# A projection by seven block products in place of eight

## The chip, the cores and the metric

The kernel runs on one core of one Trainium2 chip. The metric is the device time of one execution in microseconds (us). The engines are TensorE (PE), VectorE (DVE), ScalarE (ACT), GpSimd (POOL) and SyncE (SP), which issues DMAs.

## The reference

One hybrid decoder layer on 2048 tokens of 1024 features. The part that the change touches is the projection `u = h @ w_in` and what is done with its columns:

```python
mod = c @ w_ada[l] + b_ada[l]
shift, scale, gate = jnp.split(mod, 3, axis=-1)
h = rms_norm(x, norm_g[l]) * (1.0 + scale[:, None, :]) + shift[:, None, :]
u = h @ w_in[l]
(m_q, m_k, m_v, m_o, m_z, m_i, m_f,
 f_q, f_k, f_v, f_z, f_f) = jnp.split(u, SPLIT_IDX, axis=-1)
qk = jax.nn.silu(causal_depthwise_conv(jnp.concatenate([m_q, m_k], axis=-1), conv_w[l], conv_b[l]))
fq = rms_norm(f_q.reshape(B, S, F_HEADS, F_DH), fox_qnorm_g[l])
fk = rms_norm(f_k.reshape(B, S, F_HEADS, F_DH), fox_knorm_g[l])
...
y_m = head_layer_norm(h_m, mlstm_norm_g[l]) * jax.nn.silu(m_z)
y_f = h_f * jax.nn.silu(f_z)
x = x + gate[:, None, :] * (jnp.concatenate([y_m, y_f], axis=-1) @ w_out[l])
```

Behind the projection come a chunkwise mLSTM over 4 heads, a causal attention with forget gates over 8 heads, and the output projection.

## The kernel before

The program has three stages. The first is `modulate_and_project`; the attention (`forgetting_heads`) and the mLSTM with the output projection (`memory_heads_and_output`) follow it. Order and waits are written out by hand for each engine; nothing is scheduled by a planner.

**The projection.** The features of h lie on the partitions: `a_h_hi` and `a_h_lo` are 8 k-tiles of 128 features by 2048 tokens, the high and the low part of each number in fp32r. A feature tile is 128 columns of `w_in`, loaded into one half of `w_in_land` (512 KB) and split by DVE into `w_in_hi` and `w_in_lo` (`split_w`, L437 and L439). Its product (`project`, L703) is, for each of four blocks of 512 tokens and each k-tile, three matmuls of 128x512: hi by hi, hi by lo, lo by hi, 96 in all. The 24 tiles take turns in the two halves of PSUM, `ps_u[:, 0]` and `ps_u[:, 1]`, four banks each, so that one tile is worked up while the next is multiplied. The first tile is multiplied block by block while h is being made (L783). Then come the 8 tiles of the attention's q and k (`head_means`, L727, gives the mean square of each head by 64 small-weight matmuls put between those of the next tile), 4 tiles of the mLSTM's z, then the values (`value_step`, L745: h is the weight there and 512 columns of `w_in` stream, 12 units of 96 matmuls), then 8 convolved tiles (`tap_done`, L664) and 4 tiles of the attention's z. The last tile is multiplied in two parts with the first scores of the attention between them.

**What is done with a tile.** For q and k: ACT copies PSUM to `u_copy` (L858), squares it (L926), takes Ln and Exp of the means (L928, L930); DVE splits the squares (L542, L544), scales (L547) and splits the result (L553, L555). For a convolved tile: one activation, three taps on DVE (L664), a sigmoid, a product (L673). For z: a sigmoid (L935) and a product (L584). POOL only issues the stores (`store`, L362), through `scratch_qkT` and `scratch_arrays` in DRAM.

**The gate chain.** Between the z tiles and the values a chain of short scans and tiny DMAs makes the gates of both branches (L377 to L414 on POOL, L591 to L630 on DVE, L942 to L950 on ACT). ACT takes the first value unit (`take_unit`, L957) only behind it, and PE's third unit needs the bank of the first.

## Time and profile before

| | us |
|---|---|
| median of 3 runs | 1593.46 |
| lowest, highest | 1593.31, 2150.24 |
| span of the profiled execution | 1588.2 |
| PE busy in it | 1515.7 |

The time is that of a whole execution; the span runs from the first to the last instruction of the profiled one, and lies 5.3 us below the median. "Busy" counts the time in which an engine has an instruction in work. Matmuls overlap, so the mean of one (390 ns) is longer than the step from one to the next.

### The profile page before, as it was taken

The page shows a single profiled execution, that of the slowest core. Times are in us where ns is not written, and L with a number is a line of the kernel's source. Part 1 is how long each engine was busy: PE and PEld are TensorE (multiplying, and loading weights), DVE is VectorE, ACT ScalarE, POOL GpSimd, SP SyncE. Part 2 cuts the span into 40 slices and gives each one's busy share as a digit, 9 for nine tenths or more (in the row PEclk, how much of TensorE's full clock was granted, in tenths as well). Part 3 has the DMA queues.
Part 4 walks back from the last instruction along what each step waited for, and adds up shares of the span by engine and source line. Part 5 has one row for each costly group of instructions (what it writes and reads, how often), then busy time and mean ns, then how long its engine had stood idle before and what let it go on. Part 6 is the DMA issues. An engine that isn't in the chain of part 4 may idle for free.

```text
span 1588.2 us, 21410 instructions
## 1 busy us (share of the span) xinstructions
PE 1515.7 (95%) x7913; PEld 1152.1 (73%) x7913; DVE 792.8 (50%) x1835; ACT 533.7 (34%) x812; POOL 174.9 (11%) x237
## 2 busy tenths in 40 slices
PE   2999999999899999999999899999999997999998
PEld 2677877887788888888888665555555555888886
DVE  5845445321120100355541585766766747677674
ACT  4842323201111111222211566565655644222220
POOL 2000000002000000000000312103112000222121
PEclk8999999999999999999999999999999998999999
DMA  9313133241341311121232534223161037576761
GB/s 346 133 32 131 68 132 112 101 145 34 107 149 61 99 67 65 42 79 53 79 132 80 151 102 133 54 75 126 45 177 46 16 91 241 175 189 184 182 198 54
DMA packets 128569, 178.09 MB, mean 112 GB/s; under 512 B 8764, under 2 KB 90824, under 8 KB 123416
## 3 DMA queue, kind: packets, MB, share of 16 engines
q1 hardware_dynamic: 119488, 129.75, 27.5%
q0 software_dynamic: 9008, 47.36, 7.9%
q8 instruction: 46, 0.75, 0.2%
q14 instruction: 27, 0.22, 0.1%
HBM read 116.93 MB, written 60.16 MB: 112 GB/s over the span
## 4 chain that ended last, share of the span: by engine, by line
PE 80%; DVE 8%; ACT 5%; DMA 3%; issue 2%; POOL 1%; SPq 0%; DVEq 0%; POOLq 0%; ACTq 0%
PE a_ps_u L703 26%; PE a_ps_u L745 14%; PE m_ps_out L1804 11%; PE f_ps_o L1341 8%; PE f_ps_t L1316 7%; PE f_ps_s L1304 7%; PE a_ps_u L727 1%; DVE stage L481 1%; DVE u_copy L547 1%; DVE stage L555 1%; ACT work L928 1%; PE m_ps_m L1779 1%; ACT work L930 1%; PE m_ps_m L1780 1%; PE m_ps_m L1783 1%
## 5 line engine op out<-in xcount | busy, mean ns | idle before, releaser
L703 PE MATMUL a_ps_u<-a_h_hi,w_in_hi 128*128 128x512 f32 x736 | 286.9, 390 | 0.9 <-DVEq L519 0.9
L703 PE MATMUL a_ps_u<-a_h_lo,w_in_hi 128*128 128x512 f32 x736 | 286.6, 389 | 0.0
L703 PE MATMUL a_ps_u<-a_h_hi,w_in_lo 128*128 128x512 f32 x736 | 198.1, 389 | 0.0
L703 PEld LDWEIGHTS a_ps_u<-a_h_hi,w_in_hi 128*128 128x128 f32 x736 | 138.1, 188 | 31.8 <-issue 3.2
L703 PEld LDWEIGHTS a_ps_u<-a_h_hi,w_in_lo 128*128 128x128 f32 x736 | 138.2, 188 | 28.8
L703 PEld LDWEIGHTS a_ps_u<-a_h_lo,w_in_hi 128*128 128x128 f32 x736 | 138.2, 188 | 28.2
L745 PE MATMUL a_ps_u<-v_hi,a_h_hi 128*128 128x512 f32 x384 | 150.5, 392 | 6.4 <-ACT stage L957 6.4
L745 PE MATMUL a_ps_u<-v_hi,a_h_lo 128*128 128x512 f32 x384 | 150.3, 392 | 0.0
L437 DVE CAST w_in_hi<-w_in_land 128x1024 fp32r<-128x1024 f32 x24 | 16.6, 691 | 178.4 <-PE a_ps_u L703 93.5
L1474 ACT ACTIVATE f_probs_t<-f_ps_t 128x512 f32<-128x512 f32 (+1 forms) x128 | 65.2, 548 | 98.4 <-PE f_ps_t L1316 98.4
L957 ACT ACTIVATE stage<-a_ps_u 128x512 f32<-128x512 f32 x48 | 28.3, 597 | 198.8 <-PE a_ps_u L745 196.8
L745 PEld LDWEIGHTS a_ps_u<-v_hi,a_h_hi 128*128 128x128 f32 x384 | 72.7, 189 | 22.1 <-ACT stage L957 6.8
L1804 PE MATMUL m_ps_out<-m_w_hi,w_in_hi 128*128 128x512 f32 x256 | 86.4, 414 | 2.0 <-DVE m_update L1957 2.0
L745 PEld LDWEIGHTS a_ps_u<-v_hi,a_h_lo 128*128 128x128 f32 x384 | 72.6, 189 | 15.0
L1341 PE MATMUL f_ps_o<-f_probs_t,v_tok 128*64 128x512 f32 (+1 forms) x320 | 79.9, 577 | 2.5 <-DVE f_probs_t L1403 1.4
L1804 PE MATMUL m_ps_out<-m_w_lo,w_in_hi 128*128 128x512 f32 x256 | 82.1, 397 | 0.0
L1804 PE MATMUL m_ps_out<-m_w_hi,w_in_lo 128*128 128x512 f32 x256 | 81.2, 394 | 0.0
L362 POOL DMA_DIRECT2D scratch_arrays<-stage x29 | 18.3, 630 | 529.8 <-ACTq L960 219.6
L745 PE MATMUL a_ps_u<-v_lo,a_h_hi 128*128 128x512 f32 x192 | 75.6, 394 | 0.0
L1341 PE MATMUL f_ps_o<-work,v_tok 128*64 128x512 f32 (+2 forms) x320 | 73.1, 536 | 1.2 <-DVE work L1403 1.2
L1403 DVE COPY work<-f_ps_t 128x512 f32<-128x512 f32 (+1 forms) x80 | 46.5, 582 | 48.5 <-PE f_ps_t L1316 48.3
L576 DVE CAST v_hi<-w_in_land 128x512 fp32r<-128x512 f32 x24 | 10.2, 426 | 120.6 <-PE a_ps_u L745 119.5
(291 smaller groups left out, 2695.8 us busy)
## 6 DMA issues: line engine op xcount, KB each, us to landing
scratch_arrays<-stage POOLq DMA_DIRECT2D x27, 1024.0 KB, 4.6
scratch_qkT<-stage POOLq DMA_DIRECT2D x8, 2048.0 KB, 7.7
w_in_land<-in_w_in SPq DMA_DIRECT2D x24, 512.0 KB, 7.2
w_in_land<-scratch_arrays SPq DMA_DIRECT2D x32, 256.0 KB, 4.8
m_x_in<-in_x SPq DMA_DIRECT2D x16, 512.0 KB, 4.6
out<-m_result SPq DMA_DIRECT2D x15, 512.0 KB, 3.0
a_ada_rows<-in_w_ada SPq DMA_DIRECT2D x3, 2048.0 KB, 16.5
w_in_land<-in_w_in SPq DMA_DIRECT2D x24, 256.0 KB, 3.3
```

The lines of the kernel that those rows point to most:

```text
L362: pool.dma_start(out, sb_view).then_inc(stored, 16)
L437: dve.tensor_copy(w_hi[:, par], w_land[:, par]).then_inc(hi_ready, 1)
L481: dve.scalar_tensor_tensor(out=ada_sum, in0=ada_rows[k], scalar=c_cols[:, k:k + 1], in1=ada_sum, op0=ALU.mult, op1=ALU.add).then_inc(ada_a ...
L703: ins = pe.matmul(ps_u[:, par, b, :], w[:, k, :], h[:, k, cols], start=(k == 0 and i < 2 * len(blocks) and h is h_hi), stop=(k == KT - 1 a ...
L745: ins = pe.matmul(ps_u[:, half, c, :], h[:, k, first:first + P], w, start=(k == 0 and h is h_hi and w is not v_lo[k]), stop=(k == KT - 1 a ...
L957: act.activation(view[:, :, c, :], ps_u[:, u % 2, c, :].rearrange("p (j f) -> p j f", f=P), func).then_inc(v_taken, 1)
L1304: ins = pe.matmul(banks[h][:, 0:width], q_in[J][own, q, rows], k_in[c][own, k, 0:width], start=(q == HI and k == HI), stop=(k == LO))
L1316: ins = pe.transpose(ps_t[:, u % T_BANKS, r * P:(r + 1) * P], probs(n, J, h, r, slice(kt * P, (kt + 1) * P)), ident[:, :])
L1341: ins = pe.matmul(ps_o[h * F_DH:(h + 1) * F_DH, first:], v_tok[:, kt, h, :], probs_t[s % 2][:, h, first:], start=(kt == 0), stop=(kt == ke ...
L1403: dve.tensor_copy(probs_t[s % 2][:, h, first:], ps_t[:, u % T_BANKS, first:]).then_inc(taken_by_dve, 1)
L1474: act.activation(probs_t[s % 2][:, h, first:], ps_t[:, u % T_BANKS, first:], ACT.Copy).then_inc(copied_by_act, 1)
L1804: ins = pe.matmul(ps_out[:, b, :], part[:, par, k, :], w[:, k, b * NB:(b + 1) * NB], start=(k == 0 and part is y_hi and w is w_hi), stop=( ...
```

## The change

The 24 tiles are taken in pairs (f = 0, 1), and the tokens in two windows of 1024 (`WINDOW`). With the weights of a pair cut into A11, A12 (lower and upper 512 input features of the first tile) and A21, A22 (of the second), and h of a window cut into four blocks (lower and upper features by two blocks of 512 tokens), each pair and window is seven block products of four k-tiles (`product`, 84 matmuls) in place of eight (96). This is done for 20 pairs of tile pair and window. Ten of them have window 0, then the values, then ten have window 1. Four z tiles (two of them in window 0 only) and the last pair in window 1 stay plain: `PLAIN`, `last_tile`.

- The products need three differences or sums of blocks of h and four of blocks of weights. For window 0 the differences of h are written over the place of window 1's h, which is first spilled to DRAM (`spill`, 8 MB in four DMAs) and loaded again during the values; for window 1 they are written over window 0's h. DVE adds hi and lo (`raws`), POOL subtracts (`differences`), ACT and DVE split (`high_combined`, `low_combined`).
- The seven weight operands of a pair ("slots") are split anew: the sums by POOL (`sums`), the high parts by ACT (`high_slot`), the low parts of slots 0, 4 and 5 by POOL and of 1, 2, 3 and 6 by DVE (`low_slot`), all 128x512.
- The results are added up in `u_copy`: ACT copies product 0 (`take_x`), DVE does seven additions of a PSUM bank and an SBUF block (`add_up`).
- What follows is done on 128x1024 pieces per tile and window, from SBUF. The high parts of squares and of q and k, which DVE made by casts, are now made by ACT. The convolution carries three columns over the windows' border (`halo`).
- The values visit the groups as 0, 1, 2 in window 0, then 2, 1, 0 in window 1; two groups are loaded and split twice (40 pieces in place of 24).
- Loops are written out; some semaphores are merged.

Core of the diff (of the three pieces of `period` the first is POOL's, then DVE's and ACT's; PE's calls the seven products, with `head_means` of tile 1 of `prev` behind product 1 and of tile 0 behind product 3):

```diff
+NORM_PAIRS = [(NORM, 2 * i) for i in range(F_HEADS // 2)]
+CONV_PAIRS = [(CONV, 2 * i) for i in range(M_HEADS)]
+MZ, FZ = ([(GATE, first + i) for i in range(0, M_HEADS, 2)] for first in (0, M_HEADS))
+FIRST_WINDOW = NORM_PAIRS + CONV_PAIRS + FZ
+SECOND_WINDOW = NORM_PAIRS + MZ[1:] + CONV_PAIRS + FZ[:1]
+PAIRS_OF = [(0,) + pair for pair in FIRST_WINDOW] + [(1,) + pair for pair in SECOND_WINDOW]
+FIRST_PAIRS, ALL_PAIRS = len(FIRST_WINDOW), len(PAIRS_OF)
...
+            BANK = [0, 1, 2, 3, 4, 5, 1]
+            ADDS = 7
+            ON_POOL, ON_VECTOR = (0, 4, 5), (1, 2, 3, 6)
...
+            def operand(w, s):
+
+                return [(LOWER, columns(w, 0)), (UPPER, columns(1 - w, 1)), (LOWER, columns(1 - w, 0)), (LOWER, columns(1 - w, 1)),
+                        (UPPER, columns(w, 0)), (UPPER, columns(1 - w, 0)), (UPPER, columns(w, 1))][s]
...
+            A11, A12 = w_land[:, 0, 0:HALF_K, :], w_land[:, 0, HALF_K:, :]
+            A21, A22 = w_land[:, 1, 0:HALF_K, :], w_land[:, 1, HALF_K:, :]
...
+            sum_a, sum_b = (as_weights(stage[:, 1, WINDOW + i * NB:WINDOW + (i + 1) * NB]) for i in range(2))
+            SLOT_SOURCE = [A11, sum_b, sum_a, sum_a, A12, A22, sum_b]
+            SUMS_NEEDED = [0, 2, 1, 4, 0, 0, 3]
...
+                def load_pair(p):
+                    w, kind, i = PAIRS_OF[p]
+                    if p and p != FIRST_PAIRS:
+                        wait_low(sp, p - 1, 5)
+                        sp.wait_ge(sums_ready, 4 * p)
+                    for f in range(2):
+                        if p == 0:
+                            sp.wait_ge(w_split, 3 + f)
+                        load_w(f, tile_column(kind, i + f))
...
+                def sums(p, some):
+
+                    for i in some:
+                        if i == 0:
+                            for f in range(2):
+                                pool.wait_ge(w_landed[f], (2 + p + 1) * 16)
+                            if p == FIRST_PAIRS:
+                                wait_piece_free(pool, len(GROUP_OF) - 1, 1)
+                            elif p:
+                                wait_low(pool, p - 1, 3)
+                        elif i == 1:
+                            pool.wait_ge(sums_ready, 4 * p + 1)
+                            if p and p != FIRST_PAIRS:
+                                wait_low(pool, p - 1, 6)
+                        elif i == 2:
+                            wait_low(pool, p, 1)
+                        else:
+                            wait_low(pool, p, 2)
+                        out, left, right, op = ((sum_a, A21, A22, ALU.add), (sum_b, sum_a, A11, ALU.subtract),
+                                                (sum_b, A12, sum_b, ALU.subtract), (sum_a, A11, A21, ALU.subtract))[i]
+                        pool.tensor_tensor(out=out, in0=left, in1=right, op=op).then_inc(sums_ready, 1)
...
+                def period(prev, build):
+                    if build is not None:
+                        sums(build, (0, 1))
+                        low_slot(build, 0)
+                        sums(build, (2, 3))
+                    if prev is not None:
+                        store_pair(prev, (1,))
+                    if build is not None:
+                        low_slot(build, 4)
+                    if prev is not None:
+                        store_pair(prev, (0,))
+                    if build is not None:
+                        low_slot(build, 5)
...
+                def add_up(p, i):
+
+                    s = [1, 3, 2, 2, 4, 5, 6][i]
+                    out, other = [(u_block(p, 0, 1), u_block(p, 0, 0)), (u_block(p, 1, 0), u_block(p, 0, 1)),
+                                  (u_block(p, 1, 1), u_block(p, 1, 0)), (u_block(p, 0, 1), u_block(p, 0, 1)),
+                                  (u_block(p, 0, 0), u_block(p, 0, 0)), (u_block(p, 1, 0), u_block(p, 1, 0)),
+                                  (u_block(p, 0, 1), u_block(p, 0, 1))][i]
+                    dve.wait_ge(product_done, PRODUCTS * p + s + 1)
+                    if i == 0:
+                        dve.wait_ge(x_taken, p + 1)
+                    elif i != 4:
+                        dve.wait_ge(added_up, ADDS * p + [0, 1, 2, 1, 0, 3, 4][i])
+                    if i == 1:
+                        wait_u(dve, p, 1)
+                    dve.tensor_add(out, bank_of(s), other).then_inc(added_up, 1)
...
+                def period(p, prev, build, last=()):
+
+                    if prev is not None:
+                        add_up(prev, 6)
+                    low_slot(p, 6)
+                    if prev is not None:
+                        first_step(prev, 1)
+                    add_up(p, 0)
+                    if prev is not None:
+                        first_step(prev, 0)
+                    if build is not None:
+                        low_slot(build, 1)
+                    if prev is not None:
+                        second_step(prev, 1)
+                    if build is not None:
+                        low_slot(build, 2)
+                    if prev is not None:
+                        third_step(prev, 1)
+                    for i in (1, 2, 3):
+                        add_up(p, i)
+                    if build is not None:
+                        low_slot(build, 3)
+                    if prev is not None:
+                        second_step(prev, 0)
+                    if prev is not None:
+                        third_step(prev, 0)
+                    add_up(p, 4)
+                    for work_left in last:
+                        work_left()
+                    add_up(p, 5)
...
+                def product(p, s):
+
+                    w = PAIRS_OF[p][0]
+                    wait_low(pe, p, s)
+                    if p == 0 and s in (0, 2, 4):
+                        pe.wait_ge(finished, {0: 3, 2: 4, 4: 2}[s])
+                    if p == 0 and s == 1:
+                        pe.wait_ge(combined_lo, 2 * HALF_K)
+                    if p == FIRST_PAIRS and s in (0, 4):
+                        pe.wait_ge(v_taken, (UNITS - (s == 0)) * HALF_CHUNKS)
+                    if s == 0 and p:
+                        pe.wait_ge(x_taken, p)
+                    elif s == 6:
+                        pe.wait_ge(added_up, ADDS * p + 1)
+                    elif p:
+                        pe.wait_ge(added_up, ADDS * (p - 1) + {1: 7, 2: 4, 3: 2, 4: 5, 5: 6}[s])
+                    rows, cols = operand(w, s)
+                    for i, k in enumerate(rows):
+                        for part, h in ((0, h_hi), (0, h_lo), (1, h_hi)):
+                            ins = pe.matmul(bank_of(s), slots[s][:, part, i, :], h[:, k, cols],
+                                            start=(i == 0 and part == 0 and h is h_hi), stop=(i == HALF_K - 1 and part == 1))
+                    ins.then_inc(product_done, 1)
...
+                def square(p, f):
+                    n = norm_index(p, f)
+                    wait_pair(p, f)
+                    if n:
+                        act.wait_ge(means_psum, n)
+                    if p in (0, FIRST_PAIRS):
+                        act.wait_ge(finished, PLAIN + 2 * p)
+                    act.activation(work_half, u_of(p, f), ACT.Square).then_inc(squared, 1)
+                    act.wait_ge(squared, n + 1)
+                    act.activation(squares_high, work_half, ACT.Copy).then_inc(squares_hi, 1)
...
+                    high_slot(p, 6)
+                    if prev is not None and kind_of(prev) != NORM:
+                        first_step(prev, 0)
+                    take_x(p)
+                    if prev is not None and kind_of(prev) == NORM:
+                        first_step(prev, 0)
+                    if prev is not None:
+                        second_step(prev, 1)
+                    if build is not None:
+                        high_slot(build, 0)
+                        high_slot(build, 1)
+                    if prev is not None:
+                        third_step(prev, 1)
+                    if build is not None:
+                        high_slot(build, 2)
+                    if prev is not None:
+                        second_step(prev, 0)
+                    if build is not None:
+                        high_slot(build, 3)
+                    if prev is not None:
+                        third_step(prev, 0)
+                    if build is not None:
+                        high_slot(build, 4)
+                        high_slot(build, 5)
```

How the instructions now stand. A period is the time of one pair and window, p; `prev` is the pair before, being worked up, and `build` the next, whose slots are being made. DVE, q and k tiles: before, in the loop's body for one tile, behind the split of the squares:

```order
L546 ISA
L547 REGISTER_ALU [waits a_root_ready]
L547 SCALAR_TENSOR_TENSOR u_copy<-u_copy,qk_gain,work 128x2048
L552 REGISTER_ALU [waits a_half_free]
L553 CAST stage<-u_copy 128x2048 [waits a_stored]
L555 TENSOR_TENSOR stage<-u_copy,stage 128x2048 [waits a_stage_hi]
L437 CAST w_in_hi<-w_in_land 128x1024 [waits a_wi_landed1,a_u_psum]
```

DVE in the changed kernel, one period with `prev` of q or k, from the last addition of `prev` on:

```order
L884 TENSOR_TENSOR k<-stage,k 128x512 [waits a_slot_hi]
L905 TENSOR_TENSOR v_lo<-stage,squares 128x1024 [waits a_squares_hi]
L900 TENSOR_TENSOR u_copy<-a_ps_u,u_copy 128x512 [waits a_x_taken,a_product_done]
L905 TENSOR_TENSOR v_lo<-stage,squares 128x1024 [waits a_squares_hi]
L884 TENSOR_TENSOR w_in_hi<-stage,w_in_hi 128x512 [waits a_slot_hi]
L911 SCALAR_TENSOR_TENSOR u_copy<-u_copy,qk_gain,stage 128x1024 [waits a_root_ready]
L884 TENSOR_TENSOR w_in_lo<-stage,w_in_lo 128x512 [waits a_slot_hi]
L917 TENSOR_TENSOR u_copy<-u_copy,stage 128x1024 [waits a_stage_hi]
L900 TENSOR_TENSOR u_copy<-a_ps_u,u_copy 128x512 [waits a_pair_stored01,a_added_up,a_product_done]
L900 TENSOR_TENSOR u_copy<-a_ps_u,u_copy 128x512 [waits a_added_up,a_product_done] x2
L884 TENSOR_TENSOR w_in_lo<-stage,w_in_lo 128x512 [waits a_slot_hi]
L911 SCALAR_TENSOR_TENSOR u_copy<-u_copy,qk_gain,stage 128x1024 [waits a_root_ready]
```

Behind these come one more L917 and three L900. The casts are gone, and the additions and the slots' low parts (L884) stand between the steps of the two tiles of `prev`.

ACT, the same place: before, one tile:

```order
L858 ACTIVATE u_copy<-a_ps_u 128x2048 [waits a_finished,a_u_psum]
L925 REGISTER_ALU
L926 ACTIVATE work<-a_ps_u 128x2048 [waits a_finished]
L927 ISA
L928 ACTIVATE work<-a_ps_u,eps 128x2048 [waits a_means_psum]
L929 ISA
L930 ACTIVATE work<-work 128x2048 [waits a_root_ready]
```

ACT in the changed kernel, from the squares of `prev`'s tile 1 on:

```order
L1451 ACTIVATE stage<-u_copy 128x1024 [waits a_means_psum,a_added_up]
L1453 ACTIVATE squares<-stage 128x1024 [waits a_squared]
L1423 ACTIVATE k<-stage 128x512 [waits a_sums_ready,a_product_done,a_wi_landed1,a_wi_landed0]
L1429 ACTIVATE u_copy<-a_ps_u 128x512 [waits a_pair_stored00,a_product_done]
L1451 ACTIVATE stage<-u_copy 128x1024 [waits a_means_psum,a_added_up]
L1453 ACTIVATE squares<-stage 128x1024 [waits a_squared]
L1460 ACTIVATE stage<-a_ps_u,eps 128x1024 [waits a_pair_stored01,a_means_psum]
L1462 ACTIVATE stage<-stage 128x1024 [waits a_root_ready]
L1423 ACTIVATE w_in_hi<-w_in_land 128x512 [waits a_product_done,a_wi_landed1,a_wi_landed0]
L1423 ACTIVATE w_in_hi<-stage 128x512 [waits a_product_done,a_sums_ready]
L1467 ACTIVATE stage<-u_copy 128x1024 [waits a_scaled]
L1423 ACTIVATE w_in_lo<-stage 128x512 [waits a_product_done,a_sums_ready]
```

Then come L1460, L1462, L1423, L1467 and two L1423 more. The slots' high parts (L1423) stand between the steps of `prev`.

POOL, convolved tiles: before, the loop:

```order
L417 UNCONDITIONAL_BRANCH
L417 ISA
L362 ISA [waits a_finished]
L362 DMA scratch_arrays<-stage 128x2048
L417 REGISTER_ALU
L417 COMPARE_AND_BRANCH
```

POOL in the changed kernel, one period:

```order
L616 TENSOR_TENSOR stage<-w_in_land 128x512 [waits a_low_by_vector,a_wi_landed1,a_wi_landed0]
L616 TENSOR_TENSOR stage<-stage,w_in_land 128x512 [waits a_low_by_vector,a_sums_ready]
L621 TENSOR_TENSOR w_in_hi<-w_in_land,w_in_hi 128x512 [waits a_slot_hi]
L616 TENSOR_TENSOR stage<-w_in_land,stage 128x512 [waits a_low_by_vector]
L616 TENSOR_TENSOR stage<-w_in_land 128x512 [waits a_low_by_vector]
L640 DMA scratch_arrays<-stage 128x1024 [waits a_finished]
L621 TENSOR_TENSOR w_late<-w_in_land,w_late 128x512 [waits a_slot_hi]
L640 DMA scratch_arrays<-stage 128x1024 [waits a_finished]
L621 TENSOR_TENSOR w_late<-w_in_land,w_late 128x512 [waits a_slot_hi]
```

POOL now computes seven times per period, and its stores stand between. In a period with `prev` of q or k each store is two (L637).

## Rows read from the trace of the kernel before

**Rows 1.** The page's first part: busy time, share of the span, instructions of each engine.

```profile
span 1588.2 us, 21410 instructions
PE 1515.7 (95%) x7913; PEld 1152.1 (73%) x7913; DVE 792.8 (50%) x1835; ACT 533.7 (34%) x812; POOL 174.9 (11%) x237
```

**Rows 2.** Busy time by stretch: stretch, its us, busy us (instructions), TensorE clock, DMA.

```profile
95.00:358.00 263.00, 259.24 (x1131) 210.61 (x1130) 116.51 (x127) 70.45 (x41) 7.88 (x12) 1.00 0.31 109
400.00:628.00 228.00, 225.75 (x985) 186.65 (x986) 29.20 (x42) 29.16 (x49) 9.19 (x13) 0.99 0.27 89
628.00:876.00 248.00, 248.00 (x1101) 205.16 (x1101) 102.67 (x57) 53.60 (x30) 7.85 (x15) 1.00 0.26 85
```

**Rows 3.** The chain that ended last: start us, us, what.

```profile
285.69 72.15 PE a_ps_u L703 x318
...
402.25 225.84 PE a_ps_u L745 x984
628.10 247.52 PE a_ps_u L703 x1092
```

**Rows 4.** PE's waits: us in total, times, longest us.

```profile
PE a_ps_u L745 <- ACT stage L957: 6.4, 1, 6.4
```

**Rows 5.** Groups of PE matmuls: count, busy us, mean ns, idle before.

```profile
L703 PE MATMUL a_ps_u<-a_h_hi,w_in_hi 128*128 128x512 f32 x736 | 286.9, 390 | 0.9 <-DVEq L519 0.9
```

**Rows 6.** Groups of DVE, shapes apart.

```profile
L439 DVE TENSOR_TENSOR w_in_lo<-w_in_land,w_in_hi 128x1024 fp32r<-128x1024 f32 x24 | 29.4, 1226 | 0.8
...
L544 DVE TENSOR_TENSOR squares<-work,squares 128x512 fp32r<-128x512 f32 x32 | 22.2, 692 | 1.1
...
L564 DVE SCALAR_TENSOR_TENSOR modulated<-gate_piece,a_c_cols,modulated 128x1024 f32<-128x1024 f32 x7 | 9.0, 1283 | 0.6 <-DMA gate_piece<-in_w_ada 0.4
...
L1431 DVE TENSOR_TENSOR stage<-f_ps_o,gate_z 128x512 f32<-128x512 f32 x15 | 10.3, 686 | 3.6 <-PE f_ps_o L1341 3.6
```

**Rows 7.** Groups of ACT, shapes apart.

```profile
L2050 ACT ACTIVATE w_in_hi<-m_y 128x1024 fp32r<-128x1024 f32 x16 | 17.0, 1060 | 78.3 <-DVE m_y L1944 78.3
...
L928 ACT ACTIVATE work<-a_ps_u,eps 128x2048 f32<-128x2048 f32 x8 | 15.8, 1975 | 98.7 <-PE a_ps_u L727 98.7
...
L2038 ACT ACTIVATE m_diff<-m_diff 128x512 f32<-128x512 f32 x16 | 10.1, 632 | 13.3 <-DVE m_diff L1880 13.3
...
L893 ACT ACTIVATE u_copy<-u_copy,a_rstd 128x1024 f32<-128x1024 f32 x4 | 4.3, 1138 | 4.1 <-DVE a_rstd L449 4.1
```

**Rows 8.** Groups of POOL, shapes apart.

```profile
L1722 POOL TENSOR_TENSOR m_q_w<-w_in_land,m_w_in 128x512 f32<-128x512 f32 x16 | 20.7, 1297 | 49.6 <-ACT m_w_in L2032 49.4
L362 POOL DMA_DIRECT2D scratch_arrays<-stage x29 | 18.3, 630 | 529.8 <-ACTq L960 219.6 <-DVE stage L673 185.1 <-DVE stage L584 116.1
```

**Rows 9.** Timeline of 1322.5 to 1325: start us, us, engine, instruction.

```profile
1322.58 0.68 DVE L1878 TENSOR_TENSOR m_diff<-gate_cols,m_g_max 128x512 f32<-128x512 f32 x1
...
1323.02 1.37 POOL L1722 TENSOR_TENSOR m_q_w<-w_in_land,m_w_in 128x512 f32<-128x512 f32 x1 [25.37 <-ACT m_w_in L2032]
1323.30 1.64 DVE L1880 SCALAR_TENSOR_TENSOR m_diff<-m_diff,m_future 128x512 f32<-128x512 f32 x1
```

**Rows 10.** The chain between 110 and 130 us.

```profile
117.32 1.93 ACT work L930
119.25 0.03 issue
119.27 0.04 DVEq L547
119.31 0.06 issue
119.38 2.36 DVE u_copy L547
```

**Rows 11.** DMA issues of 674 to 684 us, KB, us to landing.

```profile
w_in_land<-in_w_in SPq DMA_DIRECT2D x1, 512.0 KB, 3.9
```

**Rows 12.** DMA issues of 125 to 137 us.

```profile
scratch_qkT<-stage POOLq DMA_DIRECT2D x1, 2048.0 KB, 7.7
w_in_land<-in_w_in SPq DMA_DIRECT2D x1, 512.0 KB, 9.4
```

**Rows 13.** The chain between 355 and 403 us.

```profile
367.20 2.64 POOL work L387 x5
...
400.18 2.02 ACT stage L957 x4
```

**Rows 14.** Busy time by stretch, as in rows 2, behind the wait of rows 4.

```profile
404.00:411.00 7.00, 7.00 (x24) 5.51 (x24) 0.00 (x0) 0.00 (x0) 0.00 (x0) 0.74 0.38 142
```

1017 lines of the change are left out of this document (706 added, 311 removed).

## The prediction

> **What bounds the kernel now.** I read the busy shares first, then the stretches, then the chain. PE is busy 95% of the span [rows 1]. In the projection it is more than that: 259.24 of 263 us between 95 and 358 us, 228 us of values, 248.00 of 248 us of convolved and z tiles [rows 2]. The chain that ended last runs through PE's matmuls there without a break [rows 3], and the one wait worth naming is 6.4 us behind the gate chain [rows 4]. So the projection costs what its matmuls cost, and its step is the chain's: 72.15 us for 318 and 247.52 us for 1092 [rows 3] are both 0.2267 us per 128x512 matmul; the 390 ns of the group [rows 5] counts the overlap too. DVE has 116.5 of 263 and 102.7 of 248 us to do there, ACT 70.5 and 53.6, POOL only issues [rows 2]. The question is whether the three still fit beside a shorter PE.
>
> **What is removed.** 20 pairs and windows lose 12 matmuls each: 240 x 0.2267 = 54.4 us, all on the path. What stays per pair on PE: 84 x 0.2267 = 19.0 us, and 8 matmuls of head means behind a q or k pair, 20.9 us in all (64 such matmuls in all, as before).
>
> **What is added per pair, by engine.** DVE: 11 operations of 128x512 (seven additions with PSUM, 0.69 each like L1431; four low parts, 0.69 like L544) [rows 6], 7.6 us. For a q or k pair six 128x1024 operations (1.23, scaled ones 1.28 [rows 6]), 7.5 us: 15.1 in all. For a convolved pair six taps and two products at 1.28 and small halo copies, 10.5 us: 18.1, and in the second window six tiny halo additions more, about 19.1. For a z pair 10.1. ACT: eight operations of 128x512 at 0.63, 5.0 us; q and k ten of 128x1024 at 1.06 to 1.1 [rows 7], 15.6 in all; convolved about 9.4. POOL: seven 128x512 subtractions or additions of SBUF inputs at 1.30, 9.1 us, and its stores at 0.63 each [rows 8]. By busy time each fits under 19.0 or 20.9 us, the convolved pairs barely. Two things speak against busy time as the measure.
>
> **First, DVE and POOL exclude each other.** In [rows 9] L1880 on DVE, two SBUF inputs, becomes due 0.28 us into a POOL operation with two SBUF inputs and takes 1.64 us, against about 0.69 undisturbed (its 512 columns are those of L544, 692 ns [rows 6]); POOL, which came in the middle of L1878, kept nearly its own time, 1.37 against 1.30. So DVE lost 0.95 us, and the waiting POOL got in between two DVE operations. Additions from PSUM have one SBUF input; I take them as free. For a convolved pair DVE's two-SBUF work is 4 x 0.69 + 10.3 = 13.0 us and POOL's 9.1: together 22.1 us, over PE's 19.0. The Trainium skill, "SBUF — State Buffer", section "SBUF: two separate sides", calls this port pair an exclusive lock held for the whole instruction. By that a blocked DVE operation would lose up to POOL's 1.30, not about 1.1, and my convolved period would be 0.8 us longer, 7 us over the eight of them; one clash is too few to tell.
>
> **Second, the steps of a pair are a chain across engines.** Hops cost little: ACT ends at 119.25, DVE starts at 119.38 [rows 10]; I take 0.07. For a q or k pair I follow one round from the last addition but one of `prev` (tile 1 complete) to the same point of the next pair. ACT squares and copies tile 1 (2.1) and only then makes slot 6's high part (0.63); DVE slot 6's low part (0.69), the squares' low part (1.23); PE four head means (0.91, and 0.16 for the last to end); ACT squares and copies tile 0, whose buffer those means had to free (2.1), Ln and Exp of tile 1 (1.1 and 1.06; the 1975 ns of L928 are for twice the columns [rows 7]), slots 0 and 1 (1.26); DVE slot 1 low (0.69), scale (1.28); ACT high part of tile 1 (1.06), slot 2 (0.63); DVE slot 2 low, tile 1 low, three additions, slot 3 low, scale of tile 0 (0.69, 1.23, 2.07, 0.69, 1.28); ACT high part of tile 0 (1.06); DVE its low part and two additions (1.23, 1.38). That is 24.5 us, 0.6 for nine hops, and 0.5 for one clash with POOL (slot 1's low part against POOL's of slot 0): 25.6 us against PE's 20.9, 4.7 lost, eight times: 37.6 us. Bounds: 24.5 with no hop and clash, 26.8 with two more clashes.
>
> For a convolved pair DVE itself is the chain: 18.1 us of work, 1.1 us at its head (slot 6 waits behind `start_conv`, 1.14 like L893 [rows 7], and 0.63, less the 0.69 addition), and four of POOL's seven operations (sums 0, 1, 2 and slot 0 or what of slots 4 and 5 is left over) fall among taps and products, about 1.1 us each: 18.1 + 1.1 + 4.4 + 0.2 for hops = 23.8 us, 4.8 over PE. Bounds 19.4 (no clash) and 28 (all seven in full). In the second window 24.8; the last, with no slots to build beside it, 20.4. Together 4 x 4.8 + 3 x 5.8 + 1.4 = 38 us. The weights' one landing buffer is in this loop too: the next load can start only behind slot 5's low part, about 2 us into the period; alone 512 KB land in 3.9 us [rows 11], so two in some 6, and the sums that need them come late but in time. The first pair of each window has no `prev`, and z pairs are light; they give back 3 us of lag in all. The pairs lose 37.6 + 38 - 3 = 72.6 us against PE's own time.
>
> **The borders.** (a) Start. Behind h, PE has plain tiles for 192 matmuls, 43.5 us, to about 138; product 1 needs the differences. The last 4 MB of the spill go out from about 94; 2 MB take 7.7 us [rows 12], so it ends near 111, when ACT may begin to overwrite window 1. Then four rounds of add, subtract (four POOL operations, 5.2 us), high, low; with the clashes I get 143 against 141 wanted, and say 4 us lost (0 to 12). (b) Values. They start 1.5 us later, behind DVE's last additions. The gate chain took 33.0 us from its memsets to ACT's first value unit, 367.20 to 400.18 [rows 13], and began 9.4 us into the values; now about 4 us in, but beside 8 MB of reload on the same 16 DMA engines. The 6.4 us of [rows 4] may go or stay; I take half. Net -2 (-5 to +8). 40 pieces at 1.12 us on DVE are 45 us in 260 and hidden, and so are the second window's differences, about 20 us each on DVE and POOL. (c) End. `split_last`, two more low parts in front of the last tile, 2.5 us counted in its turn of lag, and `neg_f`, k and z of the attention load later: +3 (0 to 8).
>
> **Sum.** -54.4 + 72.6 + 4 - 2 + 3 = +23 us. On the profiled span of 1588.2 that is 1611; on the median of 1593.5, 5.3 above it, **1616 us**.
>
> **Rivals.**
> *PE stays the bound* (ACT and DVE run ahead far enough, POOL's operations fall beside the additions): only borders remain, 1593.5 - 54.4 + 5 = 1544. Busy sums speak for it; it needs the 24.5 us chain to be broken, and I find no buffer that would allow it. 0.08.
> *The chain holds but POOL and DVE do not clash*: q and k 25.1 (4.2 lost), convolved 19.4 and 20.4: 33.6 + 6 - 3 + 5 - 54.4 = -13, 1581. Against it is [rows 9], a single clash. 0.2, range 1565 to 1595.
> *Weights land late* (slower): the landing buffer is single. A store of 2 MB in its way stretched one load from 3.9 to 9.4 us [rows 11, 12]; now each pair's stores (2 MB behind q and k, 1 MB else) leave POOL just before the next pair's loads. The round through the loads is, for q and k, load, two sums 2.6, slot 1's high and low 1.3, scale, high part, slots 2 and 3 and the rest of the chain above to slot 5's low part: about 19.1 + load. Up to 6.5 us of loading the DVE chain decides; at 9 the period is 28.1, at convolved pairs some 25.5: +2.5 x 8 and +1.5 x 7, about 30 us more, 1646. 0.22.
> *Clock.* PE now idles 3 to 4 us per period. After the 6.4 us wait its granted clock was 0.74 over 404 to 411 us, 24 matmuls in 7 us [rows 14]: about 2 us of work lost per such spell. PE has 4 us of slack in those periods, so mostly hidden; it adds at most 1 us each, within the upper bound.
>
> **How the numbers follow.** Forecast (1600 to 1635) 0.5, no clash 0.2, late weights 0.22, PE bound 0.08. The range leaves out PE as the bound and the ends: **1575 to 1650**. About 2%, 32 us, is what a measurement of this kernel can tell from no change; the lines are at 1561.6 and 1625.3. Faster takes the PE case and a little of the second, 0.11; slower takes late weights and a third of the forecast's own spread, 0.35; the rest, 0.54, is within 2%.
>
> **What the profile after would show.** Right: PE's busy share in the pairs near 80%; product 1 (`ps_u` bank 1) waiting for DVE's last addition, and head means waiting for the low part of the squares; period lengths near 25.6 and 24; DVE's low parts and taps with a mean well over 0.69 and 1.28 us. Wrong: periods of 19 to 21 us with PE full, or taps at 1.28 beside POOL (no clash), or ACT's slot highs waiting for `w_in_land` (late weights), or a gap of over 12 us in front of product 1 of the first pair.

## The result, and the profile after

The changed kernel takes **1628.24 us** (1626.31 to 1631.08), the kernel before 1593.38 on the same chip: ratio 1.0225, 95% interval 1.0207 to 1.0242. One of the four executions of the kernel before took 2150.24 us, far from the other three, and has no part in the ratio. The profiled execution of the changed kernel has a span of 1625.1 us against 1588.2: +36.9 us, where the prediction had +23.

The page's first part, in the form of [rows 1]:

```profile
span 1625.1 us, 21717 instructions
PE 1483.0 (91%) x7673; PEld 1118.3 (69%) x7673; DVE 986.6 (61%) x2110; ACT 656.3 (40%) x1054; POOL 472.9 (29%) x447
```

PE has 240 matmuls less and is 33 us less busy, in a longer span. PE's waits between 90 and 930 us (total, times, longest), in place of [rows 4]:

```profile
PE a_ps_u L1188 <- DVE u_copy L900: 47.3, 16, 4.8
PE a_ps_u L1231 <- ACT stage L1580: 18.7, 2, 13.6
PE a_ps_u L1201 <- DVE v_lo L905: 3.4, 4, 0.9
```

The first is product 1 waiting for DVE's last addition of the pair before, the second the values waiting for ACT, the third head means waiting for the squares' low part. Busy time by stretch, columns as in [rows 2]: two q/k periods, one convolved period, and the start of the values.

```profile
197.70:223.40 25.70, 22.36 (x91) 18.02 (x91) 14.59 (x17) 14.95 (x18) 14.03 (x11) 0.93 0.38 123
223.40:249.50 26.10, 21.88 (x95) 17.48 (x95) 14.59 (x17) 14.95 (x18) 14.38 (x11) 1.00 0.37 121
834.80:858.90 24.10, 19.31 (x81) 15.69 (x80) 22.08 (x26) 8.83 (x14) 13.28 (x9) 0.91 0.28 88
410.00:440.00 30.00, 16.36 (x63) 13.02 (x63) 5.96 (x16) 2.55 (x6) 6.58 (x12) 0.77 0.71 239
```

A period here runs from one of ACT's copies of product 0 (`take_x`, L1429) to the next. The eight behind q and k pairs are 25.7 to 27.3 us (209.5 together), the seven behind convolved pairs with slots to build 21.2 to 24.1 (161.8). In a q/k period neither DVE nor ACT is busy for more than 15 of 26 us; in a convolved one DVE is busy for 22 of 24. So the first is a chain and the second a full engine. The first two rows also show that the clock is covered there: 0.93 and 25.7, 1.00 and 26.1 (the q/k period with the lowest granted clock, 0.89, has 26.1 too). "Settled" below means the six q/k periods behind the first of each window: 25.7 to 26.2, 25.9 on average.

The account, against the span before. PE starts the plain tiles at 97.9 us in both. The pairs fill 142.4 to 381.8 and 665.8 to 902.2 us, 475.8 together; PE's own work there is 395.2 (eight of 20.9, twelve of 19.0), so 80.6 are lost. The values take 284.1 us (381.8 to 665.9) against 270.4 (357.7 to 628.1), 13.7 more. With the removed 54.4 that is +39.9; the other 3.0 come back mostly in the kernel before, where PE idled 2.9 us of the 259.8 between 97.9 and 357.7.

**The clash.** DVE's rows in a convolved period (start us, us):

```profile
834.35 3.92 DVE L928 SCALAR_TENSOR_TENSOR stage<-u_copy,params,stage 128x1023 f32<-128x1023 f32 x3
838.95 0.68 DVE L900 TENSOR_TENSOR u_copy<-a_ps_u,u_copy 128x512 f32<-128x512 f32 x1
839.55 6.81 DVE L928 SCALAR_TENSOR_TENSOR gate_piece<-u_copy,params,gate_piece 128x1023 f32<-128x1023 f32 x3
...
848.78 1.78 DVE L884 TENSOR_TENSOR w_in_lo<-stage,w_in_lo 128x512 fp32r<-128x512 f32 x1
```

and POOL's in the same stretch:

```profile
839.52 1.29 POOL L616 TENSOR_TENSOR stage<-w_in_land 128x512 f32<-128x512 f32 x1 [5.85 <-issue]
840.89 2.15 POOL L616 TENSOR_TENSOR stage<-stage,w_in_land 128x512 f32<-128x512 f32 x1
843.00 2.28 POOL L621 TENSOR_TENSOR w_in_hi<-w_in_land,w_in_hi 128x512 fp32r<-128x512 f32 x1
```

Three taps take 6.81 us beside POOL; the other tile's three, with POOL idle, take 3.92. Slot 2's low part takes 1.78 us, 0.69 undisturbed. POOL's own operations go from 1.29 to 2.2: both sides pay, unlike [rows 9], where POOL nearly kept its time. By group, DVE's taps over the run:

```profile
L928 DVE SCALAR_TENSOR_TENSOR gate_piece<-u_copy,params,gate_piece 128x1021 f32<-128x1021 f32 x8 | 16.7, 2082 | 0.3
...
L928 DVE SCALAR_TENSOR_TENSOR stage<-u_copy,params,stage 128x1021 f32<-128x1021 f32 x8 | 10.3, 1282 | 0.3
```

**The weights' round.** The chain through the last q/k period (start us, us, what):

```profile
763.87 1.28 POOL w_late L621
765.15 6.59 issue
771.74 0.02 POOLq L296
771.75 1.31 POOL stage L616
773.06 0.07 issue
773.13 2.17 POOL stage L616
775.30 0.02 issue
775.32 0.64 ACT w_in_hi L1423
775.96 0.02 issue
775.98 1.10 DVE w_in_hi L884
777.08 1.21 DVE u_copy L911
```

Slot 5's low part ends at 765.15, the two loads need to 771.74, POOL sums, ACT and DVE split slot 1, and only then does DVE scale tile 1 (L911), whose root had been there for 2.5 us: the order of DVE's queue hangs the tiles' chain on the weights. In this period ACT waited only 0.24 us for POOL's sum and DVE 1.85 us for slot 1, because the tiles' steps were late as well: PE, at the lower clock, took 5.3 us for the twelve matmuls of product 1 that stand ahead of tile 1's head means, in place of 2.7. In the five other settled periods ACT waits 1.2 us for the sum, DVE 3.2 us for slot 1, and the root of tile 1 lies ready for about 3.4 us:

```profile
723.68 1.10 DVE L884 TENSOR_TENSOR w_in_hi<-stage,w_in_hi 128x512 fp32r<-128x512 f32 x1 [3.22 <-ACT w_in_hi L1423]
```

The forecast had these as two rounds side by side.

**The values.** ACT's rows at their start:

```profile
421.47 0.21 ACT L1565 ACTIVATE a_decay<-a_decay 4x16 f32<-4x16 f32 x1 [25.72 <-DVE a_decay L1060]
431.44 0.42 ACT L1567 ACTIVATE work<-work 64x256 f32<-64x256 f32 x1 [9.75 <-DVE work L1072]
431.76 2.01 ACT L1580 ACTIVATE stage<-a_ps_u 128x512 f32<-128x512 f32 x4
...
567.77 1.06 ACT L1413 ACTIVATE a_h_hi<-raw_w_in_hi 128x1024 fp32r<-128x1024 f32 x1 [24.50 <-POOL raw_w_in_lo L594]
```

The gate chain runs from POOL's first load of it (L694, 387.20) to ACT's first value unit at 431.76: 44.6 us, beside the 8 MB that come back, against 33.0 in [rows 13], whose row at 367.20 is the same load. (The prediction calls its 33.0 us "from its memsets", but there are none in them: those of the kernel before start at 363.36. The 46 us of the expectations are counted from the changed kernel's memsets, 385.46, and 46 against 33 compares two different stretches.) PE waits 13.6 us, and 5.0 more at 571.8, where ACT stands 24.5 us in front of a combined tile with a value unit queued behind it.

### The profile page after: what moved, and what is told of

Its sections match the earlier page's. It is cut to its first block, busy times and chain, and to the rows that moved or that the text cites. A ratio compares the mean times of both kernels' runs of the same rounds, so it can differ in the third digit from the quotient of the medians.

```text
span 1625.1 us, 21717 instructions
## 1 busy us (share of the span) xinstructions
PE 1483.0 (91%) x7673; PEld 1118.3 (69%) x7673; DVE 986.6 (61%) x2110; ACT 656.3 (40%) x1054; POOL 472.9 (29%) x447
## 4 chain that ended last, share of the span: by engine, by line
PE 35%; DVE 7%; issue 3%; DMA 3%; SPq 2%; ACT 2%; POOL 1%; DVEq 0%; ACTq 0%; POOLq 0%
PE m_ps_out L2438 8%; PE f_ps_o L1975 7%; PE f_ps_t L1950 7%; PE f_ps_s L1938 7%; DMA m_o_in<-scratch_arrays 2%; SPq L2269 2%; PE a_ps_u L1162 1%; DVE gate_piece L928 1%; PE a_ps_u L1188 1%; DVE stage L928 1%; DVE u_copy L900 1%; PE m_ps_s L2396 1%; PE m_ps_m L2414 1%; PE m_ps_m L2417 1%; PE m_ps_m L2413 1%
## 5 line engine op out<-in xcount | busy, mean ns | idle before, releaser
L1188 PE MATMUL a_ps_u<-a_h_hi,w_in_hi 128*128 128x512 f32 x320 | 119.7, 440 | 48.0 <-DVE u_copy L900 47.3
L1188 PEld LDWEIGHTS a_ps_u<-a_h_hi,w_in_hi 128*128 128x128 f32 x320 | 68.3, 213 | 70.4 <-issue 54.6
L616 POOL TENSOR_TENSOR stage<-w_in_land 128x512 f32<-128x512 f32 x40 | 64.8, 1621 | 138.8 <-issue 113.7
L900 DVE TENSOR_TENSOR u_copy<-a_ps_u,u_copy 128x512 f32<-128x512 f32 x140 | 91.0, 684 | 19.2 <-PE a_ps_u L1188 10.5
L1188 PE MATMUL a_ps_u<-a_h_hi,w_in_lo 128*128 128x512 f32 x320 | 102.5, 391 | 0.0
L1188 PE MATMUL a_ps_u<-a_h_hi,w_late 128*128 128x512 f32 x320 | 101.8, 389 | 0.0
L2364 POOL TENSOR_TENSOR m_result<-m_update,m_x_in 128x1024 f32<-128x1024 f32 x15 | 35.9, 2396 | 163.3 <-DVE m_update L2591 163.3
L1026 DVE CAST v_hi<-w_in_land 128x512 fp32r<-128x512 f32 x40 | 19.5, 488 | 105.2 <-PE a_ps_u L1231 105.1
L621 POOL TENSOR_TENSOR w_late<-w_in_land,w_late 128x512 fp32r<-128x512 f32 x40 | 59.4, 1489 | 43.4 <-ACT w_late L1423 42.9
```

Of the source, the lines that this page charges most:

```text
L616: pool.tensor_tensor(out=out, in0=left, in1=right, op=op).then_inc(sums_ready, 1)
L621: pool.tensor_tensor(out=slots[s][:, 1], in0=SLOT_SOURCE[s], in1=slots[s][:, 0].bitcast(F32), op=ALU.subtract).then_inc(low_by_pool, 1)
L900: dve.tensor_add(out, bank_of(s), other).then_inc(added_up, 1)
L1188: ins = pe.matmul(bank_of(s), slots[s][:, part, i, :], h[:, k, cols], start=(i == 0 and part == 0 and h is h_hi), stop=(i == HALF_K - 1 an ...
L2364: pool.tensor_tensor(out=result[:, par, :], in0=update[:, par, :], in1=x_in[:, par, :], op=ALU.add).then_inc(added, 1)
```

## The experiments

Each group of runs shared one chip with the kernel before; what is compared is the ratio to it. The changed kernel's is 1.0225. 0.001 is 1.6 us.

(GpSimd is POOL in the rows.)

**1. GpSimd's arithmetic nearly taken away.**

```diff
- pool.tensor_tensor(out=out, in0=left, in1=right, op=op)
+ part = slice(0, P) if p in (0, FIRST_PAIRS) else slice(0, 2)
+ pool.tensor_tensor(out=out[:, :, part], in0=left[:, :, part], ...)
```

(and the same in `low_slot`.)

> Left out: in 18 of the 20 pairs GpSimd's four sums and three low parts touch 2 of each 128 columns, so the weights of those pairs are partly stale; all waits and all other work stay. Changed kernel: 1628.2 us, q/k pairs 26.1 us, convolved pairs 22.8 and 24.0. The prediction's theory (DVE's and GpSimd's two-input operations keep each other waiting; the q/k pairs are a chain over ACT and DVE of 24.5 to 25.1 us): convolved pairs fall to 19.4 and 20.4, taps of tile 0 back to 1.28 us, q/k pairs to 25, 1628 - 25 - 9 = 1594. Rival (in the q/k pairs the round through the weights decides, load, sums, slot 1, and the scaling stands behind slot 1 on DVE): q/k pairs fall by the 3.3 us that DVE waits there, to under 23, 1628 - 25 - 26 = 1577. No clash: convolved pairs stay at 23 to 24, 1610 or more.

Ratio **0.9894** (0.9869 to 0.9920), 1579.01 us. The seven convolved periods are 16.5 to 19.6 us, 130.5 together against 161.8 (a period can be shorter than PE's 19.0 when the copy that starts it came late); late in the run they are PE's 19.0 and little more, and the taps of both tiles are alike:

```profile
L932 DVE SCALAR_TENSOR_TENSOR stage<-u_copy,params,stage 128x1021 f32<-128x1021 f32 x8 | 10.3, 1282 | 0.3
L932 DVE SCALAR_TENSOR_TENSOR gate_piece<-u_copy,params,gate_piece 128x1021 f32<-128x1021 f32 x8 | 10.3, 1282 | 0.3
```

So whatever a convolved period has over PE's work is paid for GpSimd's operations. The settled q/k periods fall to 23.0 to 24.4, 23.9 on average, between the two theories: less than the 25 of the prediction, not the under 23 of the weights' round. The time alone, 1579, would have spoken for the rival's 1577; it comes from convolved periods shorter by 31 us in all, not 25, and from the windows' first periods, shorter by 5 us.

**2. Small loads.**

```diff
- load_w(f, tile_column(kind, i + f))
+ sp.dma_start(w_land[:, f, 0:1], w_view[:, 0:1, bass.ds(column, P)])
```

> Left out: for every pair behind the first, the load of the weights brings one of the eight k blocks (64 KB in place of 512 KB a tile); the rest is stale. A load should land in some 2.5 us in place of 6.5. The prediction's theory (up to 6.5 us of loading the DVE and ACT chain decides): q/k pairs keep 25.5 to 26.1 us, 1624 to 1628. Rival (the round through the weights decides in q/k pairs): q/k pairs fall by 3 us or more until the other chain holds them, 8 x 3.3 = 26, 1602; the convolved pairs, where DVE has 21 of 23 us busy, keep their length in both.

Ratio **1.0133** (1.0105 to 1.0161), 1617.55 us: 15 us less. Settled q/k periods are 24.6 to 25.1 us, 24.8 on average (25.9 before), convolved ones 21.1 to 24.1, nearly as they were. So 0.9 us a q/k period came, 7.4 over the eight, where the rival wanted 3.3 each. Another 5.2 us come from the first period of each window, which neither theory had named: 20.6 to 16.8 and 20.5 to 19.0. There too DVE waits for slot 1, 9.9 us in the first, 6.1 with small loads. The row tells why: DVE's wait for slot 1 shrinks from 3.22 to 1.91 us and stays there,

```profile
736.25 1.36 DVE L888 TENSOR_TENSOR w_in_hi<-stage,w_in_hi 128x512 fp32r<-128x512 f32 x1 [1.91 <-ACT w_in_hi L1427]
```

since ACT makes slot 1 behind Ln and Exp of tile 1 anyway. Experiment 1 has the same 1.91, and 23.9 us. So, if the three simply add: the chain 23.9, the clash 0.9 on top (experiment 2 less experiment 1), late weights 1.1 (the changed kernel less experiment 2).

**3. The tiles' steps ahead of the weights' steps** (the order of the calls, in short).

```diff
 # DVE, behind q and k pairs
- low_slot(build, 1); second_step(prev, 1); low_slot(build, 2); third_step(prev, 1)
- add_up 1, 2, 3; low_slot(build, 3); second_step(prev, 0); third_step(prev, 0)
+ second_step(prev, 1); low_slot(build, 1); third_step(prev, 1); add_up 1, 2, 3
+ low_slot(build, 2); second_step(prev, 0); third_step(prev, 0); low_slot(build, 3)
 # ACT
+ third_step(prev, 1) ahead of slot 1, second_step(prev, 0) ahead of slot 2, third_step(prev, 0) ahead of slot 3
```

> Whole computation, another order behind q and k pairs: DVE scales tile 1 before slot 1's low part, ACT makes tile 1's high part before slot 1 and Ln and Exp of tile 0 before slot 2, DVE scales tile 0 before slot 3. If what holds the q/k pairs is that the tiles' steps stand behind the weights' steps in the queues of DVE and ACT, the two rounds part: 26.1 falls to about 22, 8 x 4 = 32 us, 1596. If the round through the weights holds them by itself (6.5 load, seven GpSimd operations, four low parts, 22 to 24 us), 1612 to 1620. If the chain across the engines is what the prediction counted and no order shortens it, 1624 to 1628.

Ratio **1.0114** (1.0091 to 1.0138), 1612.71 us, 18 us less with every operation kept; settled q/k periods 23.6. The order in the two queues, no operation, was worth 2.3 us a period, 17 us over the eight. The clock is not the reason: all settled periods here have a granted clock of 1.00, and the changed kernel's settled period at 1.00 is 26.1 us long. The theory's 22 us and 1596 did not come; the time is that of the second expectation, a round through the weights of 22 to 24 us. That this round holds the 23.6 is not shown: no further move (experiments 6, 9 and 12) made the periods shorter.

**4. The reload spread between the value pieces**, one of its four transfers behind each of the first four steps of the `load_ada` loop.

> Whole computation: the 8 MB that come back from DRAM go out in four pieces between the later loads of the values, behind the gate chain, and not together with its start. Theory: beside the 8 MB the gate chain takes 46 us in place of 33, and PE's wait for the first value units is 13.6 us in place of 6.4; without them 33 us again and, since it starts 4 us into the values, about 1 us of wait: 1628 - 12 = 1616. Rival: the tiny stores and loads of the gate chain are slow by themselves, the wait stays above 10, and the 8 MB now hold up value pieces: 1628 or more.

Ratio **1.0221** (1.0194 to 1.0248): no change. The gate chain is shorter (35.6 us from its first load in place of 44.6; its end 422.7 in place of 431.8), so the traffic beside it cost 9.0 of its 11.6 extra us, and the wait is 4.7 us, but now value pieces come late, 3.5 and 1.6 us, and PE has a granted clock of 0.89 and 0.94 in two 30 us stretches where it had 0.77 and 1.00 before. The traffic had only been moved onto the next loads.

**5. All seven operations on DVE.**

> Whole computation: GpSimd's four sums and three low parts move to DVE in all pairs but the first of each window; GpSimd only issues stores. In the changed kernel each of them that falls among DVE's taps and products makes one of these some 1.0 us longer (2.27 us against 1.28), and done on DVE it costs 0.69. If the two engines really exclude each other, moving the work costs nothing in the convolved pairs, although DVE has 21 of 24 us busy: 7 x 0.69 = 4.8 us more work against about 4.0 us of clash gone, 23.5 and 24.8 us, and the q/k pairs gain, since load, sums and slot 1 take 2.7 us less: 26.1 to about 24, so 1628 - 16 + 6 = 1618. If the longer instructions in the trace are not a loss of DVE (they are stretched while it waits for something else), convolved pairs grow by the whole 4.8 us: 1628 - 16 + 34 = 1646.

Ratio **1.0283** (1.0259 to 1.0308), 1639.05 us. The convolved periods are 22.4 and 23.8 us (expected: 23.5 and 24.8), 0.3 less than with GpSimd's help, though DVE does 4.8 us more: the stretched instructions are a real loss, and the help was worth nothing there. The Trainium skill, "Perfetto Trace Analysis", section "Optimizing Scalar/DVE Operations", says that moving operations between these two might not help; this trace agrees. The expectation for q/k pairs was wrong: 27.1 to 28.1 us, 1.5 longer. The sums now stand in DVE's queue between the squares and the scaling of tile 1, in the tiles' chain: four of the moved operations, 2.8 us, where the wait for slot 1 had been. These periods also have a granted clock of only 0.86 to 0.94; what each of the two costs was not tried apart.

**6. More moves behind q and k pairs**: slot 6 behind the squares of both tiles, the stores of tile 0 ahead of slot 4, and `wait_low(sp, p - 1, 4 + f)` in place of `5` in front of each load.

> Whole computation, the first reordered kernel and three more moves behind q and k pairs: slot 6's two parts behind the squares' low part of tile 1 (1.3 us off the tiles' chain), the stores of tile 0 ahead of the low part of slot 4 (ACT waited 2.0 to 2.2 us for them before taking product 0), and the first tile's weights fetched behind slot 4 in place of slot 5 (3 us sooner for half of the 512 KB). The first reordering left 23.6 us. If the chain across ACT and DVE decides there, 22.3, 8 x 1.3 = 10 us less, 1602 by that kernel's 1612.7; if the weights' round decides, it is shorter as well by 1 to 3 us and the time is the same or better; if it is the clash of DVE and GpSimd that fills what is left, 23 or more and no gain beyond 5 us, 1608. Convolved pairs: 22.8 and 24.0 in all cases, or 1 less if their late weights matter.

Ratio **1.0157** (1.0128 to 1.0186): worse than experiment 3, and outside all three expectations. Its settled q/k periods are 24.4 to 24.7. In front of product 0's copy ACT waits 2.9 to 3.2 us, not 2.0 to 2.2, mostly for the store of `u_copy` of two pairs before, and the squares of tile 0 now stand right behind that wait. That this is the cause is a reading; experiment 9 does not bear it out.

**7. The values.** Two of the four transfers of the reload in the last two steps of the `load_ada` loop, two behind pieces 20 and 21 of the values; ACT alternates `high_combined(1, k)` with `take_unit(6 + k)`.

> Whole computation, values alone: the 8 MB come back still later (two of four transfers with the last pieces of the gate row, two behind them), when few value pieces are due, and ACT makes the combined tiles of the second window one by one between the units of values, not two by two. Spread between the value pieces the transfers left 4.7 us of the 13.6 us wait and put 3.5 + 1.6 us and a lower clock in their place. Theory: with the traffic behind the gate row the wait is about 4.7 and nothing takes its place, -9 us, and the 5.0 us wait (ACT held for 24.5 us by GpSimd's subtraction of the second combined tile) goes: 1628 - 14 = 1614. Rival: the traffic now arrives too late for the seventh unit, or DVE's in-order queue makes PE wait for value pieces there: 1622 or more.

Ratio **1.0112** (1.0086 to 1.0139), 1612.85 us, 18 us less. From product 0's copy of the last pair of one window to that of the first of the next it is 285.3 us in place of 303.7. PE's waits between 370 and 665 us:

```profile
PE a_ps_u L1236 <- ACT stage L1585: 4.2, 1, 4.2
```

The 5.0 us wait is gone, 13.6 became 4.2, and no wait over 1 us came in their place. That is 14.4 of the 18 us. Most of the rest is the lower clock around a wait: of the 134 matmuls that PE does in 30 us of steady values, the changed kernel does 63 between 410 and 440 us (granted clock 0.77) and 104 between 560 and 590 (0.94), this one 108 (0.94) and 134 (1.00). The two edits were not tried apart. The three tiny stores of the gate chain still take 7.4 to 13.1 us.

**8. Experiments 6 and 7 together.**

> Whole computation: the edits of the two kernels before it together (q/k pairs in the new order, the values with late traffic and separate combined tiles). They touch different stretches, so the gains should add: 1628 - 26 - 14 = 1588, about the kernel before the change (1593.4); the convolved pairs keep the 3.8 and 4.8 us that the clash costs each. If the stretches share a cause (the clock, or DMA traffic carried from one to the next), less than the sum: 1595 or more.

Ratio **1.0029** (1.0014 to 1.0043), 1598.73 us: the gains add (1.0157 and 1.0112 make 1.0044). The 1588 of the expectation had counted 26 us for the order, of which experiment 6 brought 11.

**9. The squares of tile 0 ahead of product 0's copy.**

> Whole computation. The second reordered kernel got slower than the first (q/k periods 24.6 against 23.6 us): with the squares of tile 0 behind the taking of product 0, ACT waits 3.1 us for the store of `u_copy` of two pairs before. Here the squares of tile 0 come first on ACT, product 0, its addition and slot 6 behind them; GpSimd stores tile 1 ahead of the fourth sum, and makes the low parts of slots 4 and 5 ahead of the stores of tile 0. If that store wait was what held the tiles' chain: q/k periods 22.9, 8 x 3.2 us less than the changed kernel, 1602; if the round through the weights (load 6.5 to 6.9 us beside 2 MB of stores) holds them at 24, 1610 to 1614.

Ratio **1.0230** (1.0210 to 1.0249): the gain of experiment 3 gone. Settled periods are 24.8 to 25.9, and the first period of each window, which had no part in the theories, is longer by 2.9 and 4.3 us than in the changed kernel. POOL's second sum waits 0.7 to 1.7 us for slot 6, which had been moved back once more, and the weights come later for it. ACT, too, stands idle ahead of the squares of tile 0 until PE has done tile 1's head means (4.2 us at 740.4), now with product 0's copy and slot 6 queued behind them. Which of the two costs more was not tried. This was expected in neither theory.

**10. GpSimd's work divided behind convolved pairs.**

```diff
+ if build is not None and prev is not None and PAIRS_OF[prev][1] == CONV:
+     sums(build, (3,))          # GpSimd; sums 0 to 2 and slot 0's low part on DVE, behind taps of tile 0
```

> Whole computation: only behind convolved pairs, the first three sums and slot 0's low part move from GpSimd to DVE; the fourth sum and the low parts of slots 4 and 5, which fall beside DVE's additions from PSUM or its idle time, stay on GpSimd. With all seven on GpSimd the periods were 22.8 and 24.0, with all seven on DVE 22.4 and 23.8. If only what falls beside DVE's taps and products costs, the split has three operations less on DVE (2.1 us) and little clash: 20.8 and 22, 7 x 2 = 14 us less, 1614. If additions from PSUM are blocked as well, or the three fall on products: 22.4 and 23.8 again, 1625.

Ratio **1.0179** (1.0160 to 1.0198), 1623.84 us. The seven periods are 153.6 us together, 8.2 less than 161.8: 21.6 and 23.0. The taps beside which POOL is now idle:

```profile
836.84 3.92 DVE L948 SCALAR_TENSOR_TENSOR gate_piece<-u_copy,params,gate_piece 128x1023 f32<-128x1023 f32 x3
```

And the sum that stays on GpSimd, beside DVE's additions from PSUM:

```profile
846.62 2.08 DVE L920 TENSOR_TENSOR u_copy<-a_ps_u,u_copy 128x512 f32<-128x512 f32 x3
846.78 1.30 POOL L616 TENSOR_TENSOR stage<-w_in_land 128x512 f32<-128x512 f32 x1 [15.82 <-DVE w_in_lo L886]
```

Neither is slowed: three additions in 2.08 us, the sum in 1.30. The prediction had taken this as given. 2.9 us of clash went, 2.7 us of work (four of 0.69) came; the rest of the 1.2 us is the low part of slot 2, 0.69 in place of 1.78. Over experiment 5, which has three operations more on DVE, it is 0.8 us a period and not the 2.1 of their time; why was not followed up.

**11. Experiments 7, 9 and 10 together.**

> Whole computation: the edits of the two kernels before it and the late traffic and separate combined tiles of the values (which measured 15 to 18 us). If the gains add as they did before (-10 and -15 gave -29.5 together): 1628 - 18 - 14 - 15 = 1581, 0.8% under the kernel before the change. If e9's or e10's gain does not come, 1590 to 1598, level with it.

Ratio **1.0075** (1.0059 to 1.0091), 1608.37 us: the three add up (1.0071), and experiment 9 kept its loss.

**12. Experiments 3, 7 and 10 with two edits of the loads and stores.**

> Whole computation: the first reordering behind q and k pairs (23.6 us periods; its ratio to the kernel before 0.0111 under the changed kernel's 1.0225), the division of GpSimd's work behind convolved pairs (0.0046 under), the late traffic and separate combined tiles of the values (0.0113 under), and two edits that shorten the weights' round: the first tile's weights fetched behind slot 4 (it took 2 us off the first period and the one before the last of each window), and tile 1 stored in the gap ahead of the fourth sum. If the three gains add: 1.0225 - 0.0270 = 0.9955, 1586; with the two edits of the round some 4 us more in all, 0.993, 1582. If the round through the weights was not what held 23.6 us, 0.9955 stands. If the combinations hinder each other, as the reordering with the store wait did: 1.000 or more.

Ratio **0.9985** (0.9974 to 0.9997), 1590.60 us: 0.15% under the kernel before and 2.4% under the changed one, with all of the computation. The three gains alone would have made 0.9955; the settled q/k periods are 24.5, not 23.6, and all eight are 10 us longer than in experiment 3, while the first period of each window is 1.6 and 0.8 us shorter than there, and the last one behind convolved pairs 1.7 and 1.8 shorter than in experiment 10. The store of `u_copy` lands in 5.0 us, 4.1 in experiment 3, and ACT waits for it:

```profile
713.02 0.60 ACT L1481 ACTIVATE u_copy<-a_ps_u 128x512 f32<-128x512 f32 x1 [4.04 <-DMA scratch_qkT<-u_copy]
```

In experiment 3 the same row has 2.04. That the earlier load takes the DMA time from the stores fits this, but the two edits were not tried apart. The version without these two edits was not run; that it would reach 0.9955 is an estimate.

## Why the prediction was right or wrong

- **54.4 us removed.** Right: 240 matmuls fewer, and 19.0 us periods in experiment 1.
- **Busy sums.** Right for q/k periods: DVE 14.6 us (15.1 forecast), ACT 14.95 (15.6). For convolved ones DVE's own work was put some 1.2 us too high: without the clash, in experiment 1, it is 16.8 to 17.5 us in the first window and 17.5 to 17.9 in the second, not 18.1 and 19.1.
- **q/k pairs, 25.6 us.** Settled periods are 25.7 to 26.2, all eight 42.3 us over PE against 37.6. The number is close and its parts are not, so the closeness is partly luck. The chain of 24.5 and 0.6 is 23.9 (experiment 1); one clash of 0.5 is 0.9; and late weights, which the prediction kept apart as a rival that decides only beyond 6.5 us of loading, add 1.1. Its round of "19.1 + load" holds (19.7 and 6.6 in the chain shown above), but it is no second round beside the first: the queues of DVE and ACT tie the two, as experiments 2 and 3 show. The statement that no buffer would allow the chain to be broken missed that an order would shorten it.
- **Convolved pairs, 23.8 and 24.8 us.** Mechanism right and shown by experiments 1 and 10; the size high by about what DVE's work was put too high: 22.7 to 23.1 (21.2 for the first) and 24.0: 28.8 us over PE in seven against 36.6. ACT's slot highs do wait for `w_in_land` here (4.0 us at 839.47), the sign given for late weights, but small loads took only 0.3 us off each of these periods. Four clashes of 1.1 were put at 4.4 us and measured 4.0 (2.9 in the taps, 1.1 in slot 2). That POOL keeps its time was wrong (2.2 for 1.3), and of no weight, as POOL had time. By the lock that the Trainium skill, "SBUF — State Buffer", section "SBUF: two separate sides", describes as held for the whole instruction, up to 1.3 would be lost each time; the trace has 1.0, nearer to my 1.1. Three taps and three of GpSimd's operations, 7.8 us one behind the other, were done in 6.8, from 839.5 to 846.4. (Eight times the 0.8 us that the prediction names for that lock is 6.4, not 7.)
- **First pairs and z pairs give back 3.** Wrong: the edges of the two windows cost 9.5 us over PE's own work where, with the last convolved pair, 1.6 were to be won. Late weights are part of it: with small loads the first periods of the two windows are 5.2 us shorter (experiment 2). The rest was not tried apart.
- **Start, +4.** Nothing: product 0 starts at 142.4 us, product 1 does not wait.
- **Values, -2 (-5 to +8).** The step that failed. They cost +13.7. The prediction named the 8 MB beside the gate chain and gave it no price; the chain took 11.6 us more (44.6 for 33.0), 9.0 of them for this traffic (experiment 4), and the wait grew by 7.2 though the chain began 4 us sooner. The second wait, ACT's queue with combined tiles ahead of units, was costed at nothing as "hidden": DVE and POOL have time for these differences, but ACT waits in order. Experiment 7 took back 18 us by edits to these two alone.
- **End, +3.** The wait for the last tile's low parts is there, 3.3 us; the end as a whole came out level.

In sum: pairs +8 against the forecast, start -4, values +16, the rest -6: +14, which makes the 1611 of the span into 1625. The median is 12 above the forecast of 1616, not 14, because the 5.3 us between span and median in the kernel before are 3.1 here. That the pairs are within 8 us of 72.6 owes something to luck: q/k pairs +4.7, convolved pairs -7.8, the windows' edges +11.1. The value was inside the range and inside the forecast's own 1600 to 1635, but just past the 2% line, to which 0.35 had been given, and most of the miss comes from a border that the working had treated in a few lines.

## What to carry to other kernels

Here GpSimd's help to DVE was worth nothing while both were in operations with two inputs in SBUF (22.4 and 23.8 us a period without it, 22.8 and 24.0 with it), and 0.8 us a period when what was left of it stood beside additions from PSUM (21.6 and 23.0): look at what the first engine is doing when the helper works. Where two rounds pass through the same in-order queues, the order there is part of each round's length; go through it operation by operation and put the steps of the longer one first, and give every step moved backwards a price in the other round. Price a bulk transfer by the small transfers that a serial chain has in flight beside it, and look at what is queued behind each wait of an engine that is mostly idle.
